# HGRN of the x stream by pairs of heads, in instructions of 512 elements

## The diff under test

Two heads are handled together. The arrays are laid out so that one instruction of 512 elements does for a pair what four of 128 did: p and r (or u and w) of two heads. That is one doubling and one operand instruction for each level and direction. A level's four score products fill a whole bank. The score tiles are no longer multiplied with the values one by one: levels 0 to 5 are put together in one tile by VectorE (masked multiply, then predicated copies), levels 6 to 8 by ScalarE (copies of rectangles), and one set of value products for each pair follows. The order of slabs is f, b, f, b, q, q of a pair, with the output gates one pair later. Output gate and low part move from VectorE to GpSimd, except for the last pair. The output goes into the buffers that hold the layer's other activations, and for three tiles of the output projection the blocks of the first six heads are multiplied beside the last pair's scores; the norm that follows uses other buffers for its result. The diff without removed lines of the old functions:

```diff
+HX = []
+for _pair in range(HG_PAIRS):
+    if _pair:
+        HX += [("g", 2 * _pair - 2), ("g", 2 * _pair - 1)]
+    HX += [(_kind, 2 * _pair + _n) for _n in range(2) for _kind in "fb"]
+    HX += [("q", 2 * _pair), ("q", 2 * _pair + 1)]
+HX += [("g", HG_HEADS - 2), ("g", HG_HEADS - 1)]
 
...
+        HX_HALVES = [2, 2, 2, 2, 2, 2, 1, 1, 1, 1]
+        HX_LAST = 9
+        HX_TAKEN_V, HX_TAKEN_A = 6, 3
+        HX_EARLY = {6: 0, 7: 1, 8: 2}
+
...
+        def hx_score_pe(pe, pair, l):
+            bank, wu, q = psum[4 + l % 2], hx_wu[l % 2], hx_kqk[pair % 2][:, 1, :, :]
+            pe.wait_ge(hx_wu_f, 10 * pair + l + 1)
+            if l == 0:
+                pe.wait_ge(*freed_by(hx_tile_of(pair, "q")))
+            else:
+                pe.wait_ge(hx_wu_b, 9 * pair + l)
+            if 2 <= l <= 7:
+                pe.wait_ge(hx_taken_v, HX_TAKEN_V * pair + l - 1)
+            if l == 8:
+                pe.wait_ge(hx_taken_a, HX_TAKEN_A * pair + 1)
+            for n in range(2):
                 for c in range(TT):
+                    to = 1 - c if l == 8 else c
+                    u = q[:, n, c * P:(c + 1) * P] if l == 0 else wu[:, 1, n, to * P:(to + 1) * P]
+                    mm = pe.matmul(bank[:, (2 * n + c) * P:(2 * n + c + 1) * P], wu[:, 0, n, c * P:(c + 1) * P], u,
                                    start=True, stop=True)
+            mm.then_inc(hx_scored, 1)
+
+        def hx_pv_pe(pe, pair):
+            if pair == 0:
+                pe.wait_ge(*freed_by(first_tile["hg_xv"] + 7))
+                pe.wait_ge(state_ready, HG_HEADS)
+            else:
+                pe.wait_ge(lin_norm, pair)
+            pe.wait_ge(hx_taken_v, HX_TAKEN_V * (pair + 1))
+            pe.wait_ge(hx_taken_a, HX_TAKEN_A * (pair + 1))
+            pe.wait_ge(hx_wu_f, 10 * (pair + 1))
+            pe.wait_ge(hx_wu_b, 9 * (pair + 1))
+            for n in range(2):
+                h, o = 2 * pair + n, psum[SUMS][:, n * T:(n + 1) * T]
+                for d in range(2):
+                    pe.matmul(o, hg_s[:, h, d, :], hx_wu[HX_LAST % 2][:, d, n, :], start=n == 0 and d == 0, stop=False,
+                              skip_group_check=True)
                 for c in range(TT):
+                    mm = pe.matmul(o, hg_vx[:, c, h * P:(h + 1) * P], hx_a[:, n, c, :], start=False, stop=c == 1,
                                    skip_group_check=True)
+            mm.then_inc(hx_pv, 1)
+
+        def hx_sum_pe(pe, pair):
+            pe.wait_ge(lin_sq, pair + 1)
+            if pair:
+                pe.wait_ge(lin_rms, pair)
+            pe.matmul(psum[TURN][:], K("ones"), hx_sq.rearrange("p n t -> p (n t)"), start=True, stop=True)\
+                .then_inc(lin_sum, 1)
+
...
+        def hg_out_part_pe(pe, j, b0, b1):
+
+            s, o = start["hg_out"] + j, first_tile["hg_out"] + j
+            if b0 == 0:
+                bank_free(pe, o)
+                pe.wait_ge(lo_ready, s + 1)
+            pe.wait_ge(lin_ready, (b1 + 1) // 2)
+            for b in range(b0, b1):
+                w = slice(b * P, (b + 1) * P)
+                mm = three(pe, psum[o % 4][:, 0:T], w_hi[s % RING][:, w], w_lo[s % RING][:, w], h_hi[:, b, :], h_lo[:, b, :],
+                           b == 0, b == KD - 1)
+            if b1 == KD:
+                mm.then_inc(slab_used, 1)
...
+            for p in range(HG_PAIRS + 1):
+                for step, halves in enumerate(hx_fill(p)):
+                    for k, half in halves:
+                        hx_slab_pe(pe, k, half)
+                    if p == HG_PAIRS and step in HX_EARLY:
+                        hg_out_part_pe(pe, HX_EARLY[step], 0, KD - 2)
+                    if p and step < HX_LAST:
+                        hx_score_pe(pe, p - 1, step)
+                    elif p:
+                        hx_pv_pe(pe, p - 1)
+                    if p >= 2 and step == 0:
+                        hx_sum_pe(pe, p - 2)
+            hx_sum_pe(pe, HG_PAIRS - 1)
+            for j in range(len(HX_EARLY)):
+                hg_out_part_pe(pe, j, KD - 2, KD)
+            for j in range(len(HX_EARLY), KD):
+                hg_out_part_pe(pe, j, 0, KD)
+
...
+        def two(x, first, apart, m):
+
+            full = x[:]
+            return bass.AP(tensor=full.tensor, offset=full.offset + first,
+                           ap=[full.ap[0], [apart, 2], [2 * m, 2 * T // (2 * m)], [1, m]])
+
+        def edges(x, first, apart, m):
+
+            full = x[:]
+            return bass.AP(tensor=full.tensor, offset=full.offset + first,
+                           ap=[full.ap[0], [apart, 2], [2 * m, 2 * T // (2 * m)], [0, m]])
+
+        SIZE = 2 * T
+
+        def hx_level_dve(dve, pair, l):
+            kqk, rp, wu = hx_kqk[pair % 2], hx_rp[pair % 2], hx_wu[l % 2]
             if l == 0:
+                dve.wait_ge(f_ready, 2 * HG_HEADS + 4 * (pair + 1))
+                if pair == 0:
+                    dve.wait_ge(state_done, HG_HEADS)
+                else:
+                    dve.wait_ge(hx_scored, 9 * pair)
+                dve.memset(rp[:, 0, :, :], 1.0).then_inc(hx_ones_f, 1)
+                dve.tensor_tensor(wu[:, 0, :, :], kqk[:, 0, :, :], kqk[:, 2, :, :], ALU.add).then_inc(hx_wu_f, 1)
+                return
+            if l == 1:
+                dve.wait_ge(hx_ones_f, pair + 1)
+                dve.wait_ge(*freed_by(hx_tile_of(pair, "q")))
+                if pair:
+                    dve.wait_ge(hx_pv, pair)
             else:
+                m = STEPS[l - 2]
+                near = two(rp, 0, SIZE + m, m)
+                dve.tensor_tensor(near, near, edges(rp, SIZE + 2 * m - 1, -m, m), ALU.mult).then_inc(hx_run_f, 1)
+                dve.wait_ge(hx_run_f, 8 * pair + l - 1)
+                dve.wait_ge(hx_scored, 9 * pair + l - 1)
+            if l == HX_LAST:
+                dve.tensor_tensor(wu[:, 0, :, :], kqk[:, 1, :, :], rp[:, 1, :, :], ALU.mult).then_inc(hx_wu_f, 1)
+                return
+            m = STEPS[l - 1]
+            dve.tensor_tensor(two(wu, 0, SIZE + m, m), two(kqk, 0, SIZE + m, m), two(rp, 0, SIZE + m, m), ALU.mult)\
+                .then_inc(hx_wu_f, 1)
+
+        def hx_level_pool(pool, pair, l):
+            kqk, rp, wu = hx_kqk[pair % 2], hx_rp[pair % 2], hx_wu[l % 2]
+            if l == 1:
+                pool.wait_ge(hx_ones_b, pair + 1)
+                pool.wait_ge(*freed_by(hx_tile_of(pair, "q")))
+                if pair:
+                    pool.wait_ge(hx_pv, pair)
+            else:
+                m = STEPS[l - 2]
+                near = two(rp, 3 * SIZE + m, -SIZE - m, m)
+                pool.wait_ge(hx_wu_b, 9 * pair + l - 1)
+                pool.tensor_tensor(near, near, edges(rp, 2 * SIZE, m, m), ALU.mult).then_inc(hx_run_b, 1)
+                pool.wait_ge(hx_run_b, 8 * pair + l - 1)
+                pool.wait_ge(hx_scored, 9 * pair + l - 1)
+            if l == HX_LAST:
+                pool.tensor_tensor(wu[:, 1, :, :], kqk[:, 1, :, :], rp[:, 2, :, :], ALU.mult).then_inc(hx_wu_b, 1)
+                return
+            m = STEPS[l - 1]
+            pool.tensor_tensor(two(wu, SIZE, m - SIZE, m), two(kqk, SIZE, SIZE + m, m), two(rp, 2 * SIZE, SIZE + m, m),
+                               ALU.mult).then_inc(hx_wu_b, 1)
+
+        def hx_within(rows=slice(None)):
+
+            full = hx_a[rows, 0, 0, 0:P]
+            return bass.AP(tensor=full.tensor, offset=full.offset, ap=[full.ap[0], [2 * T, 2], [T + P, TT], [1, P]])
+
+        def hx_take_dve(dve, pair, l):
+            dve.wait_ge(hx_scored, 9 * pair + l + 1)
+            at = psum[4 + l % 2][:].rearrange("p (n c t) -> p n c t", n=2, c=TT)
+            mask = K("both")[:, l * P:(l + 1) * P]
+            if l == 0:
+                if pair:
+                    dve.wait_ge(hx_pv, pair)
+                dve.tensor_tensor(hx_within(), at, mask.unsqueeze(1).unsqueeze(1).to_broadcast([P, 2, TT, P]), ALU.mult)\
+                    .then_inc(hx_taken_v, 1)
+                return
+            dve.wait_ge(hx_taken_v, HX_TAKEN_V * pair + l)
+            dve.copy_predicated(hx_within(), mask.bitcast(mybir.dt.int32).unsqueeze(1).unsqueeze(1)
+                                .to_broadcast([P, 2, TT, P]), at).then_inc(hx_taken_v, 1)
+
+        def hx_take_act(act, pair, l):
+
+            act.wait_ge(hx_scored, 9 * pair + l + 1)
+            if l == HX_TAKEN_V:
+                act.wait_ge(hx_taken_v, HX_TAKEN_V * (pair + 1))
+            bank = psum[4 + l % 2]
+            if l == 8:
+                ins = act.activation(hx_a[:].rearrange("p n c t -> p n (c t)")[:, :, P:P + T],
+                                     bank[:].rearrange("p (n t) -> p n t", n=2), ACT.Copy)
+            else:
+                m = LEVELS[l - 1]
+                for b in range(P // m):
+                    rows, other = slice(m * b, m * (b + 1)), m * (b ^ 1)
+                    full = hx_a[rows, 0, 0, other:other + m]
+                    to = bass.AP(tensor=full.tensor, offset=full.offset,
```

(228 more changed lines are left out.)

118 lines of the change are left out of this document (13 added, 105 removed).

## The computation

```python
def chunk_scan(q, k, g, v, s0, need_out):      # S_t = diag(exp(g_t)) S_(t-1) + k_t v_t^T, o_t = S_t^T q_t
    def step(S, inp):                          # one chunk
        qc, kc, gc, vc = inp
        b = jnp.cumsum(gc, axis=2)
        ...
        o_inter = jnp.einsum('bhck,bhkv->bhcv', qc * jnp.exp(b), S)
        diff = jnp.where(tri[:, :, None], b[:, :, :, None, :] - b[:, :, None, :, :], -jnp.inf)
        a = jnp.einsum('bhtk,bhsk,bhtsk->bhts', qc, kc, jnp.exp(diff))
        return S_new, o_inter + jnp.einsum('bhts,bhsv->bhtv', a, vc)

def hgrn2_bidir(hx, hc, w_in, w_out, o_gain, lb, need_ctx_out):
    q, f_fw, f_bw, inp, gate = jnp.split(h @ w_in, HG_SPLITS, axis=-1)    # for x and for the context
    f = lb + (1.0 - lb) * jax.nn.sigmoid(fl)                              # k = 1 - f, g = log(f)
    ...
    ox_f, _ = chunk_scan(qx, kxf, gxf, vx, sc_f, True)
    ox_b, _ = chunk_scan(flip(qx), flip(kxb), flip(gxb), flip(vx), sc_b, True)
    o = rms_norm(ox_f + flip(ox_b), o_gain) * jax.nn.silu(gate)
    return o @ w_out
```

## The kernel as it stood

| what | value |
| --- | --- |
| median of 3 runs | 2717.62 us (2715.43 to 2718.38) |
| the profiled execution | 2717.19 us, span 2715.4 us |
| mean granted TensorE clock | 0.957 of full speed |
| PE, DVE, ACT, POOL busy | 92%, 67%, 52%, 11% of the span |

### One profiled run, no edit

The page is one execution under the profiler, slowest core; times in us unless marked ns, Lnnn a source line. Parts: engine busy times, 40 slices in busy tenths (PEclk is TensorE's granted clock), DMA queues, the critical chain, the costliest instruction groups (busy, mean ns, idle before and its releaser), DMA issues.

```text
span 2715.4 us, 50072 instructions
## 1 busy us (share of the span) xinstructions
PE 2508.6 (92%) x19812; PEld 2355.5 (87%) x19812; DVE 1812.7 (67%) x2809; ACT 1421.1 (52%) x2251; POOL 300.3 (11%) x386
## 2 busy tenths in 40 slices
PE   5788998999999988879999979999999998998999
PEld 2565677999999978779999968999999997898999
DVE  6896655766766688867666564766666655466765
ACT  6455644765754754437555434455445443444553
POOL 2341000000001066620000000000000010000000
PEclk8898998999999999989999978999999997899999
DMA  7564422555555422225655621445565562245554
GB/s 291 201 245 174 146 72 93 174 183 216 193 193 175 167 79 84 72 78 190 208 197 194 203 98 65 171 158 177 193 202 201 188 214 69 95 145 176 176 197 143
DMA packets 114372, 441.17 MB, mean 162 GB/s; under 512 B 6832, under 2 KB 7856, under 8 KB 113712
## 3 DMA queue, kind: packets, MB, share of 16 engines
q1 hardware_dynamic: 114224, 439.15, 46.9%
HBM read 438.07 MB, written 1.05 MB: 162 GB/s over the span
## 4 chain that ended last, share of the span: by engine, by line
PE 77%; DVE 13%; ACT 4%; issue 3%; DMA 2%; POOL 1%; SPq 0%; ACTq 0%; DVEq 0%; POOLq 0%
PE bank L461 22%; PE bank L463 21%; PE bank L462 21%; DVE w_lo L452 3%; PE bank L1181 3%; PE bank L1196 2%; DMA raw<-in_ada 2%; DVE rstd L1152 2%; ACT w_hi L443 1%; DVE raw_lo L544 1%; PE bank L1183 1%; PE bank L1204 1%; PE bank L1767 1%; DVE hg_w L1527 1%; PE bank L557 1%
## 5 line engine op out<-in xcount | busy, mean ns | idle before, releaser
L452 DVE TENSOR_TENSOR w_lo<-raw,w_hi 128x1024 fp32r<-128x1024 f32 (+2 forms) x730 | 875.3, 1205 | 461.0 <-ACT w_hi L443 459.3
L461 PE MATMUL bank<-h_hi,w_hi 128*128 128x256 f32 x3744 | 1070.5, 286 | 36.6 <-DVE h_lo L716 15.1
L462 PE MATMUL bank<-h_lo,w_hi 128*128 128x256 f32 x3744 | 1048.2, 280 | 0.0
L463 PE MATMUL bank<-h_hi,w_lo 128*128 128x256 f32 x3744 | 1047.8, 280 | 0.0
L443 ACT ACTIVATE w_hi<-raw 128x1024 fp32r<-128x1024 f32 (+2 forms) x730 | 746.0, 1029 | 403.7 <-PE bank L463 402.2
L461 PEld LDWEIGHTS bank<-h_hi,w_hi 128*128 128x128 f32 x3744 | 715.1, 191 | 48.4 <-issue 28.6
L462 PEld LDWEIGHTS bank<-h_lo,w_hi 128*128 128x128 f32 x3744 | 716.8, 191 | 1.1
L463 PEld LDWEIGHTS bank<-h_hi,w_lo 128*128 128x128 f32 x3744 | 715.7, 191 | 0.0
L461 PE MATMUL bank<-act_hi,w_hi 128*128 128x256 f32 x1232 | 340.7, 277 | 0.0
L463 PE MATMUL bank<-act_hi,w_lo 128*128 128x256 f32 x1232 | 340.4, 276 | 0.0
L462 PE MATMUL bank<-act_lo,w_hi 128*128 128x256 f32 x1232 | 340.4, 276 | 0.0
(11 more groups left out here) (284 smaller groups left out, 3571.3 us busy)
## 6 DMA issues: line engine op xcount, KB each, us to landing
raw<-in_b_up SPq DMA_DIRECT2D x88, 1024.0 KB, 4.8
raw<-in_up SPq DMA_DIRECT2D x66, 1024.0 KB, 4.9
raw<-in_ada SPq DMA_DIRECT2D x48, 1024.0 KB, 5.0
raw<-in_b_down SPq DMA_DIRECT2D x48, 1024.0 KB, 4.8
raw<-in_down SPq DMA_DIRECT2D x36, 1024.0 KB, 4.9
raw<-in_hg_x SPq DMA_DIRECT2D x16, 1024.0 KB, 4.9
raw<-in_b_gla SPq DMA_DIRECT2D x16, 1024.0 KB, 4.8
raw<-in_b_ga SPq DMA_DIRECT2D x16, 1024.0 KB, 5.0
```

What stands on the lines that cost most here:

```text
L452: dve.tensor_tensor(w_lo[k % RING][:, 0:width], raw[p % RAW][:, place, 0:width], w_hi[k % RING][:, 0:width], ALU.subtract).then_inc(lo_rea ...
L461: pe.matmul(out_ap, a_hi, b_hi, start=start, stop=False)
L462: pe.matmul(out_ap, a_hi, b_lo, start=False, stop=False)
L463: return pe.matmul(out_ap, a_lo, b_hi, start=False, stop=stop)
```

## On the chip

The edit hardly moved the run time (-0.24%).

The changed kernel takes 2710.49 us (median of 11 runs, 2706.96 to 2711.68) against 2716.37 us of the kernel before on the same chip: ratio 0.9976 with the 95% interval 0.9967 to 0.9985. By the ratio it is faster by 6.5 us; the forecast of 2694 us meant 22 to 24. The profiled execution has a span of 2707.7 us against 2715.4.

A forecast was written before the change was run, and what follows sets the result against it. The prediction took VectorE's serial list in lockstep with TensorE as the old bound and GpSimd as the new one, at 46 to 47 us a pair. 26 - 7 - 4 + 6 = 21 us gained, with less contention 24: 2694 us, between 2677 and 2711.

The forecast's parts named there:

- four pairs: Stretch from first to last decay product, 957.4 to about 1169 us: four pairs at 46.5 us, 186 instead of 212 us.
- later start of the first pair: Start of the stage: the chain starts two slabs later for its pair, about 7 us lost.
- norm and gate of the last pair: End of the last pair: longer by 4 us, for the reciprocal over 512 elements.
- output projection, after the last pair: Output projection, 23 us before: three of its eight tiles mostly done already, 6 us less.
- the hope for less contention: In the pairs: narrower contention of the two engines may give some more, so 24 us gained instead of 21.
- GpSimd becomes the bound at 46 to 47 us a pair.: In the pairs: GpSimd's 17 products (37 us), output instructions, gaps and value product set the time, against 53 us before.
- the 31 us that the prediction priced: TensorE in the pairs: 288 value matmuls become 32, up to 31 us less, leaving about 35 us a pair.
- I estimate 0.7 us: VectorE in the pairs: one 512-element instruction at 0.7 us against 1.6 us for four of 128, eight times a pair and direction.
- The rival, a lower clock with slower wide products: In the pairs: TensorE's clock halves, GpSimd's products take 2.7 us, a pair over 56 us, 2728 us; slower had 0.06.

## Looking back

### Why the prediction was wrong

The prediction had the direction, and three of its four terms within 2 us. The sum (26 - 7 - 4 + 6 = 21 us, and 3 more hoped for) was wrong in the largest, the time of a pair of heads. From the first score product to the last value product the four pairs took 1171.6 - 958.6 = 213.0 us before and 1165.7 - 967.4 = 198.3 us after.

| term | forecast | measured in the two traces |
| --- | --- | --- |
| four pairs | 212 to 186 us, 26 gained | 213.0 to 198.3 us, 14.7 gained |
| later start of the first pair | 7 lost | 967.4 - 958.6 = 8.8 lost |
| norm and gate of the last pair | 4 lost | 1171.6 to 1177.0 was 5.4 us, 1165.7 to 1174.6 is 8.9: 3.5 lost |
| output projection, after the last pair | 6 gained | 1177.0 to 1200.6 was 23.6 us, 1174.6 to 1193.3 is 18.7: 4.9 gained |

The measured terms give 14.7 - 8.8 - 3.5 + 4.9 = 7.3 us; the two spans differ by 7.7. Of the some 17 us that are missing, 11 are in the pairs, and 3 more are the hope for less contention.

- **"GpSimd becomes the bound at 46 to 47 us a pair."** This step failed. Its 512-element products took 1.5 to 1.6 us, not 2.2 us, so the cost of 128 and 256 elements did not carry on in proportion, and it was busy 119 us in the stretch from 957 to 1177, 30 us a pair where 41 had been counted. It idled 63 us ahead of its operand products; 28 of these lie at the three hand-overs from pair to pair, about 9 us each where the prediction put 3. With its products replaced by three memsets in a row, so that it worked more of the time than before (21.5 of 30 us), the kernel was still 22 us faster than the changed one (ratio 0.9895 to the kernel before against 0.9976), and the same as with one memset each (0.9896). What bound the pairs were two other things, below.
- **The main cause: the new order of VectorE's list closed a loop between the engines.** In the kernel before, the low part of a new slab came one step after the slab whose place it takes; in the changed kernel it comes in the same step and ahead of the next level. So the end of a slab's products, ScalarE's evacuation and rounding, VectorE's low part, the next level's decay and operands, and its score products follow one another in each step that ends a slab, eight of a pair's ten. VectorE's wait for the rounded slab rose from 3.4 to 48.6 us. Moving the low parts one step later, with the same instructions, gave 2695.46 us (0.9925) and cut that wait to 9.5 us; bringing the kernel before into the new order made it 49 us slower (1.0186) with a wait of 72.0 us. The order is thus worth 14 of the missing 17 us. That this brings the time within 2 us of the forecast 2694 us is partly luck: GpSimd was not the bound there either (it idled 42 us ahead of its operand products), VectorE's own products had grown. The prediction summed each engine's list and did not look at what stands in front of what in it. The 288 value products had cost 48.2 us and the 32 cost 8.2, more than the 31 us that the prediction priced; that so little of these 40 us arrives fits a TensorE that waits for VectorE, 39 us of the stretch before and 48 us after, but no run takes the value products alone.
- **"I estimate 0.7 us" for VectorE's 512 elements.** True only without a neighbour: 0.69 us alone, up to 1.78 us beside a GpSimd product, 1.22 us in the mean. Four narrow ones had cost 1.6 us, so the wide one saved 0.4 us where 0.9 was counted; over 16 of them a pair that is 16 x 0.53 = 8.5 us. The prediction even hoped for less contention ("so 24" instead of 21); there was more: a narrow product took 0.28 us at best and 0.40 in the mean, a wide one 0.69 and 1.22. With GpSimd's products replaced by memsets VectorE's took 0.72 to 0.75 us and the kernel 2687.42 us (0.9896), 22 us less than the changed one. That is more than the order gave, but it is a bound and not a saving to be had, as the backward half of the work is left out. The Trainium skill, page "SBUF — State Buffer", section "SBUF: two separate sides", has it that a VectorE operation with two SBUF inputs and a GpSimd operation that reads SBUF lock each other out for a whole instruction. The trace agrees: the ends of such products alternate, beside GpSimd's memsets VectorE's products take 0.69 us in the median, and predicated copies from a PSUM bank take 0.73 us with GpSimd's products and without.
- **Both together** (low parts later, memsets for GpSimd's products): 2664.05 us, 0.9802. That is 1.74% below the changed kernel, where the single edits gave 0.51% and 0.80%. With only the order mended VectorE is busy 27 of 30 us and its products take 1.3 to 1.5 us; with only the products made fast it waits 59.9 us. The two overlap: each hides part of what the other costs.
- **The rival, a lower clock with slower wide products** (a pair over 56 us, 2728 us; by the sum's own terms 56 us a pair give 2732) is partly seen. TensorE's granted clock fell from 0.95 to 0.87 over the stretch. It was lowest at 1130 to 1150 us, 0.57, where a level's score products took 2.08 us against 1.16 us at the higher of its two levels; but 1040 to 1070 us was down too, 0.82 against 0.94. GpSimd's wide products took 1.6 and not 2.7 us, and no pair reached 56: from value product to value product the pairs took 54.1, 52.6 and 42 us, the last one with two slabs and three early tiles in place of eight slabs. The clock does not order the runs: with the low parts one step later it was 0.88 over the stretch and the kernel 14 us faster. What the lower clock cost in the pairs stays open.
- **The early start of the output projection** was worth 7 us (2716.98 us without it, 1.0002 of the kernel before). All that the change gained in total is of that size; the savings in the pairs (14.7 us) did little more than pay for the later start and the longer end (12.3 us).

What stays open: how much of the mended kernel's remaining pair time is the turn-taking. In the run with the order mended, the last three pairs took (1149.6 - 1007.9) / 3 = 47 us each, where the changed kernel took (1165.7 - 1016.7) / 3 = 50. An estimate from durations without a neighbour (VectorE 18 products at 0.69 and 8 low parts at 1.22 us, GpSimd 17 at 1.05 to 1.28 and two at 1.4 and 1.6 us) gives 22 plus 23, about 45 us, if no two of them overlap at all. That fits, but no run tells it from VectorE's own list, which is nearly full there too (27.0 of 30 us at 1010 to 1040).

### What to carry to other kernels

When engines hand work round in steps, write down for each engine what stands in its list ahead of the instruction that the next one waits for; a refill that is needed only several steps later belongs behind it, not in front. Four instructions of 128 elements at 0.28 us without a neighbour became one of 0.69 us, but 1.22 us in the mean beside GpSimd: cost the wide one by its time beside its neighbour. Where VectorE and GpSimd both run products with two SBUF operands, the sum of the two lists is a safer estimate than the longer one; here it fits, but is not proved. When several small gains sum to little, test the order of the list before the costs of the items, as moving one line gave more than the whole change.

### What the runs showed of the hardware that had not been expected

- A GpSimd product of 128x512 fp32 took 1.28 us (operands) or 1.05 us (decay, in place) at best, while one of 128x256 in the kernel before took 0.97 us at best and 1.10 us in the mean. Why the narrower one costs nearly as much stays open. Beside VectorE the wide one took up to 2.34 us.
- A GpSimd memset of 128x512 took 0.54 us and left VectorE's products at 0.69 us in the median (0.72 to 0.78 in the mean), even when GpSimd was busy 72% of a stretch of 30 us.
- VectorE's low part of a slab (128x1024, two SBUF inputs) took 1.23 us alone and 2.23 us beside a GpSimd product; a predicated copy of 128x512 from PSUM under a mask took 0.73 us in the mean with GpSimd's products and without.
